# Third expert matrix split one step later into one buffer, with ten raw slots in two rings

## What was changed

The third matrix of expert b is split in the step of b+1, and always into split slot 4 (slot 2 for the last expert); the first and second matrices turn through split slots 0 to 3. There are five split slots and ten raw slots: eight (0, 1, 3, 4, 6, 7, 8, 9) form a ring for first and second matrices, two (2, 5) a ring for third ones. The loads are issued in another order: the third matrix of n, then the first and second of n+4. The first two matrices of expert 2 are loaded ahead of those of expert 1. In the dense stage, the second matrix of expert 0 is split later, and its third matrix no longer there. Some semaphores are shared between the layers, and the load of a layer norm's parameters waits for the third matrix of expert 62.

```diff
-SLOTS = 6
-RAW_SLOTS = 8
+SLOTS = 5
+RAW_SLOTS = 10
+PAIR_SLOTS = 8
...
+    PAIR_AT = (0, 1, 3, 4, 6, 7, 8, 9)
+    SINGLE_AT = (2, 5)
+
     def weight_unit(b, u):
-        k = 3 * (b.c - 3) + u
-        return (k % RAW_SLOTS, k % SLOTS), 3 * b.q + k // RAW_SLOTS + 1
+        if u < 2:
+            k = 2 * (b.c - 3) + u
+            return (PAIR_AT[k % 8], k % 4), 2 * b.q + k // 8 + 1
+        k = b.c - 3
+        split_at = 2 if b.is_last() else 4
+        return (SINGLE_AT[k % 2], split_at), 4 * b.q + k // 2 + 1
...
+                def whole(b):
+                    one(b, 2, first_round)
+                    pair(b.after(4), first_round)
...
+                    pair(step(2), True)
+                    pair(step(1), True)
+                    pair(step(3), True)
+                    one(step(1), 2, True)
...
-            first_expert(1)
             for t in range(1, TILES):
                 tile_hidden_head(l, t)
                 if t + 1 < TILES:
                     dense_silu(t + 1)
             act.wait_ge(s["m1"], TILES)
-            first_expert(2)
-            act.wait_ge(s["m2"], TILES)
-            for u in range(3):
+            first_expert(1)
+            for u in range(2):
                 slots, landed = weight_unit(Step(0, 5), u)
                 heads(slots, landed)
...
-                if valid(0) and not split_early(b):
+                if valid(-1) and not b.after(-1).is_last():
+                    n = b.after(-1)
+                    slot, landed = weight_unit(n, 2)
+                    act.wait_ge(s["m2"], n.times(1))
+                    for piece in range(PIECES):
+                        matrix_head(l, slot, landed, piece)
+                if b.is_last():
                     slot, landed = weight_unit(b, 2)
-                    act.wait_ge(s["m2"], b.times(1, -1))
+                    act.wait_ge(s["m1"], b.times(1))
                     for piece in range(PIECES):
                         matrix_head(l, slot, landed, piece)
```

More of the change, by code:

```diff
@@ L93, in turns, with is_first, is_last @@
         return k * (8 // m) * self.q + k * ((self.c - 4) // m + 1)
+    def is_first(self):
+        return isinstance(self.expert, int) and self.expert == 0
+    def is_last(self):
+        return isinstance(self.expert, int) and self.expert == EXPERTS - 1
     def at(self, n):
@@ L146, in sem @@
         return ctx.enter_context(nc.semaphore(name))
-    raw = sb("raw", [P, SLOTS * UNIT])
+    raw = sb("raw", [P, 6 * UNIT])
+    with nc.sbuf_tensor("wide", [P, 2 * (SLOTS + 1) * UNIT], F32R) as wide:
+        pass
     split = sb("split", [P, 2 * SLOTS * UNIT], F32R)
+    raw_more = sb("raw_more", [P, 2 * UNIT])
     xT = sb("xT", [P, 2, 2, CHUNKS, P], F32R)
@@ L237, in build @@
     wqkv_raw = at(raw, 0, CHUNKS, QKV)
-    wqkv = split[:, :].rearrange("p (s c n) -> p s c n", s=2, c=CHUNKS)
+    wqkv = wide[:, :].rearrange("p (s c n) -> p s c n", s=2, c=CHUNKS)
     wo_raw = at(raw, 0, 3, D)
-    wo = split[:, 4 * UNIT:4 * UNIT + 2 * CHUNKS * D].rearrange("p (s c n) -> p s c n", s=2, c=CHUNKS)
+    wo = wide[:, 4 * UNIT:4 * UNIT + 2 * CHUNKS * D].rearrange("p (s c n) -> p s c n", s=2, c=CHUNKS)
     band_raw = at(raw, 3072, 2 * P)
@@ L249, in build @@
     bo = par[:, 2, :]
-    xT_late = split[:, 10 * UNIT:12 * UNIT].rearrange("p (b s c t) -> p b s c t", b=2, s=2, c=CHUNKS)
+    xT_late = split[:, 6 * UNIT:8 * UNIT].rearrange("p (b s c t) -> p b s c t", b=2, s=2, c=CHUNKS)
     def xT_of(b):
@@ L269, in raw_slot @@
     def raw_slot(slot):
-        if slot < SLOTS:
+        if slot < 6:
             return raw[:, slot * UNIT:(slot + 1) * UNIT]
-        return parf[:, 0:UNIT] if slot == SLOTS else work[:, 864:864 + UNIT]
+        if slot == 6:
+            return parf[:, 0:UNIT]
+        if slot == 7:
+            return work[:, 864:864 + UNIT]
+        return raw_more[:, (slot - 8) * UNIT:(slot - 7) * UNIT]
     def split_slot(slot):
@@ L320, in build @@
     s_moe_const = sem("s_moe_const")
-    per_layer = ("xp", "rows_even", "rows_odd", "logits", "order",
+    per_layer = ("rows_even", "rows_odd", "order",
                  "head", "tail", "xTready", "xhead", "xtail", "m1", "silu", "hidden", "hTready", "hhead",
-                 "htail", "m2", "yout", "entry", "blank", "table", "lists", "index", "over",
+                 "htail", "m2", "yout", "table", "lists", "index", "over",
                  "late_token", "ytail", "combined", "late_out", "summed",
@@ L419, in y_bank, with pair_tails, single_tails, tails @@
         return ps_y_last if late(n) and n.expert == EXPERTS - 1 else ps_y
+    PAIR_AT = (0, 1, 3, 4, 6, 7, 8, 9)
+    SINGLE_AT = (2, 5)
     def weight_unit(b, u):
-        k = 3 * (b.c - 3) + u
-        return (k % RAW_SLOTS, k % SLOTS), 3 * b.q + k // RAW_SLOTS + 1
+        if u < 2:
[4 more added lines that the diff above has]
+        return (SINGLE_AT[k % 2], split_at), 4 * b.q + k // 2 + 1
+    def pair_tails(b, u, piece):
+        return b.times(3 * PIECES, (-17 if b.is_first() else -19) + PIECES * u + piece)
+    def single_tails(b, piece):
+        return b.times(3 * PIECES, (-13 if b.is_last() else -9) + piece)
+    def tails(b, u, piece):
+        return pair_tails(b, u, piece) if u < 2 else single_tails(b, piece)
     block = ctx.enter_context(nc.Block())
@@ L478, in experts, with one @@
         def experts(l):
-            def one(b, u):
+            def one(b, u, exact):
                 (slot, _), _ = weight_unit(b, u)
@@ L487, in one @@
                 for piece in range(PIECES):
-                    if not b.at(1) or u == 2:
-                        sp.wait_ge(S[l]["tail"], b.times(3 * PIECES, PIECES * (u - 16) + piece - 1))
+                    if u == 2:
+                        if b.at(1):
+                            sp.wait_ge(S[l]["tail"], 2 * PIECES + piece + 1)
+                        else:
+                            sp.wait_ge(S[l]["tail"], b.times(3 * PIECES, -21 + piece))
+                    elif b.at(3):
+                        sp.wait_ge(S[l]["tail"], PIECES * u + piece + 1)
+                    elif b.at(4) or not exact:
+                        sp.wait_ge(S[l]["tail"], b.times(3 * PIECES, -41 + PIECES * u + piece))
+                    elif not b.before(4):
+                        sp.wait_ge(S[l]["tail"], b.times(3 * PIECES, -43 + PIECES * u + piece))
@@ L490, in one, with pair, step @@
                     expert_matrix(l, b.expert, u, slot, piece)
+            def pair(b, exact):
+                one(b, 0, exact)
+                one(b, 1, exact)
             def one_round(rnd):
                 base = 8 * rnd
-                if isinstance(rnd, int):
-                    for n in range(1, 8):
-                        for u in range(3):
[L497 to L505, removed]
+                first_round = isinstance(rnd, int)
+                def step(n):
+                    return Step(base, 4 + n, n)
+                def whole(b):
+                    one(b, 2, first_round)
+                    pair(b.after(4), first_round)
+                if first_round:
+                    if l:
+                        sp.wait_ge(s_wo, TILES)
+                    pair(step(2), True)
+                    pair(step(1), True)
+                    pair(step(3), True)
+                    one(step(1), 2, True)
+                    store_sums(l, 0)
+                    load_lists(l, 0)
+                    store_sums(l, 1)
+                    one(step(4), 0, True)
+                    store_sums(l, 2)
+                    store_sums(l, 3)
+                    sp.dma_start(tokens, c["tokens"]).then_inc(once["tokens"], 16)
+                    one(step(4), 1, True)
@@ L506, in one_round @@
                 else:
                     load_lists(l, rnd)
-                with sp.Fori(int(isinstance(rnd, int)), EXPERTS // 8) as q:
-                    for r in range(8):
-                        for u in range(3):
-                            one(Step(base + q, 4 + r, 8 * q + r), u)
-                sp.wait_ge(S[l]["tail"], 3 * PIECES * EXPERTS * (rnd + 1))
+                    pair(step(0), False)
+                    one(step(0), 2, False)
+                    for n in range(1, 4):
+                        pair(step(n), False)
@@ new lines, in one_round @@
+                    one(step(1), 2, False)
+                    pair(step(4), False)
+                pair(step(5), first_round)
+                for n in range(2, 8):
+                    whole(step(n))
+                with sp.Fori(1, EXPERTS // 8 - 1) as q:
+                    for r in range(8):
+                        whole(Step(base + q, 4 + r, 8 * q + r))
+                for n in range(EXPERTS - 8, EXPERTS):
+                    if n + 4 < EXPERTS:
+                        whole(step(n))
+                    else:
+                        one(step(n), 2, first_round)
@@ L514, in one_round @@
+                sp.wait_ge(S[l]["tail"], 3 * PIECES * EXPERTS * (rnd + 1) + (0 if first_round else 3 * PIECES))
```

(55 more changed lines are left out.)

13 lines of the change are left out of this document (5 added, 8 removed).

## The computation

```python
def expert_block(args):
    e, toks, gs = args
    xb = x2[toks]
    hb = jax.nn.silu(xb @ w1[e]) * (xb @ w3[e])
    return (hb @ w2[e]) * gs[:, None]
...
shared = (jax.nn.silu(x2 @ ws1) * (x2 @ ws3)) @ ws2
return routed + shared
```

## Where the time went without the edit

| what | value |
|---|---|
| median of three runs | 1751.6 us |
| the profiled execution's own time | 1756.83 us |
| its span in the trace | 1755.1 us |
| PE (TensorE matmul) busy | 1585.3 us, 90% |
| DVE (VectorE) busy | 1398.9 us, 80% |
| ACT (ScalarE) busy | 1201.0 us, 68% |
| DMA moved | 513.18 MB, mean 292 GB/s |
| mean granted TensorE clock | 0.953 of full speed |

### Its profile

The page is one execution under the profiler, slowest core; times in us unless marked ns, Lnnn a source line. Parts: engine busy times, 40 slices in busy tenths (PEclk is TensorE's granted clock), DMA queues, the critical chain, the costliest instruction groups (busy, mean ns, idle before and its releaser), DMA issues.

```text
span 1755.1 us, 26097 instructions
## 1 busy us (share of the span) xinstructions
PE 1585.3 (90%) x7868; PEld 1164.3 (66%) x7868; DVE 1398.9 (80%) x2112; ACT 1201.0 (68%) x1580; POOL 522.2 (30%) x501
## 2 busy tenths in 40 slices
PE   7779999999999999979889886999999998999995
PEld 7656766666666666657678774776666665666664
DVE  4858988888888888867577585889888887888886
ACT  4327888888888777761255432888888887877783
POOL 1642333332333333211000054233333322333322
PEclk9789999999999999989879988999999999999998
DMA  6678999999999999971030347899999999999994
GB/s 244 210 227 271 364 362 361 372 370 372 367 359 362 354 358 362 333 249 61 20 113 1 127 146 228 281 365 369 374 368 369 369 360 356 354 354 362 350 330 139
DMA packets 154675, 513.18 MB, mean 292 GB/s; under 512 B 28787, under 2 KB 30643, under 8 KB 154560
## 3 DMA queue, kind: packets, MB, share of 16 engines
q1 hardware_dynamic: 122016, 437.55, 66.8%
q0 software_dynamic: 32576, 74.64, 17.1%
HBM read 485.73 MB, written 59.90 MB: 311 GB/s over the span
## 4 chain that ended last, share of the span: by engine, by line
PE 22%; DMA 17%; DVE 9%; issue 5%; ACT 2%; POOL 1%; SPq 0%; ACTq 0%; POOLq 0%; DVEq 0%
PE psum L1568 16%; DMA raw<-in_expert_w 11%; DVE split L1107 5%; DMA work<-in_expert_w 2%; DMA par<-in_expert_w 2%; PE psum L1574 1%; PE psum L1886 1%; DVE xT L1118 1%; POOL table L660 1%; ACT xT L770 1%; PE psum L1859 1%; PE psum L1810 1%; ACT split L764 1%; PE psum L1873 1%; DVE xn L1291 0%
## 5 line engine op out<-in xcount | busy, mean ns | idle before, releaser
L1568 PE MATMUL psum<-split,xT 128*96 128x512 f32 (+1 forms) x3624 | 886.2, 401 | 12.7 <-DVE xn L1141 4.4
L1568 PEld LDWEIGHTS psum<-split,xT 128*96 128x96 f32 (+1 forms) x3624 | 599.8, 169 | 250.3 <-DVE split L1107 15.7
L1107 DVE TENSOR_TENSOR split<-raw,split 128x1024 fp32r<-128x1024 f32 x588 | 693.9, 1219 | 52.2 <-ACT split L764 50.2
L764 ACT ACTIVATE split<-raw 128x1024 fp32r<-128x1024 f32 x588 | 591.9, 1054 | 81.5 <-DMA raw<-in_expert_w 80.7
L703 POOL DMA_INDIRECT sums<-xn,work x124 | 186.3, 1503 | 770.0 <-ACT xn L913 465.4
L1568 PE MATMUL psum<-split,hT 128*96 128x512 f32 (+1 forms) x1584 | 388.2, 393 | 5.4 <-DVE hT L1128 3.2
L1568 PEld LDWEIGHTS psum<-split,hT 128*96 128x96 f32 (+1 forms) x1584 | 257.4, 163 | 113.7 <-DVE hT L1128 3.8
L1118 DVE TENSOR_TENSOR xT<-psum,xT 128x384 fp32r<-128x384 f32 (+1 forms) x280 | 146.2, 564 | 79.4 <-ACT xT L770 79.0
L913 ACT ACTIVATE xn<-psum,work 96x1024 f32<-96x1024 f32 x124 | 137.6, 1110 | 102.7 <-PE psum L1568 102.1
L770 ACT ACTIVATE xT<-psum 128x768 fp32r<-128x768 f32 (+1 forms) x140 | 115.5, 825 | 85.9 <-PE psum L1574 81.4
L673 POOL COPY work<-work 96x1 int32 (+1 forms) x128 | 126.7, 990 | 0.2
(11 more groups left out here) (167 smaller groups left out, 1220.0 us busy)
## 6 DMA issues: line engine op xcount, KB each, us to landing
raw<-in_expert_w SPq DMA_DIRECT2D x576, 512.0 KB, 13.8
par<-in_expert_w SPq DMA_DIRECT2D x96, 512.0 KB
work<-in_expert_w SPq DMA_DIRECT2D x96, 512.0 KB
raw<-in_shared_w SPq DMA_DIRECT2D x12, 512.0 KB, 6.9
raw<-in_attn_wqkv SPq DMA_DIRECT2D x8, 768.0 KB, 7.6
rows<-work POOLq DMA_DIRECT2D x8, 512.0 KB, 3.3
sums<-xn SPq DMA_DIRECT2D x8, 512.0 KB, 7.3
xn<-sums POOLq DMA_DIRECT2D x8, 512.0 KB, 4.8
```

The lines of the kernel that those rows point to most:

```text
L764: act.activation(split_slot(split_at)[:, 0, cols], raw_slot(raw_at)[:, cols], ACT.Copy).then_inc(S[l]["head"], 1)
L1107: dve.tensor_tensor(w[:, 1, cols], raw_slot(slots[0])[:, cols], w[:, 0, cols].bitcast(F32), ALU.subtract).then_inc(S[l]["tail"], 1)
L1568: mm = pe.matmul(out_ap, stationary(a), moving(b), start=first and k == 0, stop=last and k == len(PASSES) - 1)
```

## Expected

The prediction took the weight stream to bound the kernel late in each expert stretch. Terms -3.4 + 3.4 + 4.2 - 1.6 give 2.6 us a layer, 5 us in all, less about 1 us: 1755.5 us, range 1741 to 1764.

## Measured

New time over old: 1.0036, so close to no change.

The changed kernel takes 1757.9 us, the median of seven runs (1751.59 to 1761.1), against 1750.57 us (1748.71 to 1753.26) for the kernel before. The ratio is 1.0036, with a 95% interval of 1.0019 to 1.0053: slower by 7.3 us.

What follows compares the result with a forecast made beforehand.

Steps and rivals of the forecast that it cites:

- The weight stream sets the pace late in a stretch: Late in each expert stretch: DMA share 1.03 at 361 GB/s, 10.3 us a step, about 3.4 us of stream per matrix.
- 4.2 us more from landing to product: Saturated expert steps: from the awaited matrix's landing to the next first product about 8 us instead of 3.8, 4.2 us more.
- The awaited matrix stands one place later, 3.4 us: Expert steps: the awaited third matrix of the expert before stands one place later in the load order, costing 3.4 us.
- The stream is one matrix further ahead, 3.4 us: While slots limit the loads: the stream is one matrix further ahead, saving about 3.4 us a layer.
- the split slot fewer: Slots limiting the loads: split slots fall by one against two more raw slots, leaving the stream one matrix ahead.
- The last two steps run at 9.5 us instead of 10.3, 1.6 us back: End of a layer: the last three third matrices follow closely, so two steps run faster, 1.6 us back.
- The lighter dense stage gives about 1 us: Dense stage: being lighter, it takes about 1 us off the kernel's predicted loss.
- both slots would count in full and resident matrices hide the wait (1742 us): Strongest opposite case: idle DMA in dense stages, 4.2 us wait hidden, 2 x -5 us; faster by over 0.2%: chance 0.28.

## Afterwards

### Why the prediction was right, and which of its terms were not

The forecast was 1755.5 us against 1751.6 us, 3.9 us slower, because a landed matrix is turned into products later. Measured was 7.3 us slower (3.3 to 9.3): 1757.9 against 1750.57 us.

The main cause is that a landed matrix is turned into products later, by 4.5 us. Where the stream of weights sets the pace, late in a stretch of experts, the step now waits for the third matrix of the expert before. It is split first in the step, with all six pieces (half matrices) of the step, the silu and the transposes still to come: 8.4 us from its landing to the next first product, against 3.9 us when it waited for the second matrix, whose split came last. In the kernel before, with nothing changed but the order of the loads, so that the third matrix landed last and was still split first, the same way was 8.4 us and the time rose by 20.8 us; that edit also put the stream back by 1.1 and 0.8 MiB by expert 8, so not all of the 20.8 us is the wait. With the stream of weights made a quarter lighter, so that nothing waits for a landing, the changed kernel was 3.6 us faster than the kernel before with the same edit (1686.9 against 1690.5 us).

Near the end of the stretches the terms can be read one by one. The first product of expert 61 starts 5.5 us later than before in both layers, counted from the silu of expert 0: 3.1 and 3.7 us because it waits for the 186th matrix of the stream and not for the 185th, 4.6 and 4.5 us because the way from the landing to the product is longer, and 2.2 and 2.7 us less because the same matrix lands earlier. No run changed the wait alone. With the third matrix loaded last and also split last, in the kernel before, the wait was 4.7 us, but each matrix held its slot longer, the stream fell back by 3.0 and 3.3 MiB, and the time was 1777.0 us.

Point by point:

- "The weight stream sets the pace late in a stretch": right. The lighter stream brought the late steps from about 10.3 to 9.53 us in both kernels.
- "4.2 us more from landing to product": right; 4.5 us.
- "The awaited matrix stands one place later, 3.4 us": it is the third matrix of expert b-1 in step b, and in the new order every matrix of the pairs up to b+2 is ahead of it. One place was 3.1 and 3.7 us at expert 61, as forecast. This is read from the landings; no run isolates it.
- "The stream is one matrix further ahead, 3.4 us": right in sign, and too large. At expert 61 the same matrix landed 2.2 and 2.7 us earlier. By the silu of expert 8 it was 1.0 and 1.5 MiB further, since the DMA share of the first eight steps in layer 1 rose from 0.93 to 1.00. With two of the added slots left empty the changed kernel took 1769.1 us, 11.2 us more, and 18 us more than the kernel before. By expert 8 it was 1.5 and 1.2 MiB behind the kernel before, so two raw slots gave 2.5 and 2.7 MiB and the rest of the change took 1.5 and 1.2 back. That the rest comes from the split slot fewer, as the forecast had it, no run shows.
- "The last two steps run at 9.5 us instead of 10.3, 1.6 us back": wrong. From expert 56 to 63 the kernel before took 69.5 and 69.7 us and the changed one 69.3 and 70.7 us. The last two steps did take 9.4 and 9.5 us after, but before they took 9.1 to 9.5 us too, so there was nothing to win. (Over experts 56 to 63 a step took 9.9 us in the mean before.) The stream did end earlier, DMA share 0.87 instead of 1.03 from 1660 to 1700 us; up to 1689.8 us the steps still waited for it, and behind that no longer.
- "The lighter dense stage gives about 1 us": too small. With the lighter stream the stretches of experts were 0.8 us longer in sum and the kernel 3.6 us faster, so about 4.4 us came from outside them. They are the start of layer 0's experts, 6.7 us earlier, less 1.6 us at the change of layers and 0.9 us at the end.

The errors lie on opposite sides. The two terms that were taken off a stretch's loss, lead and last steps, were too large by about 1 and by 1.6 us a layer, which made the forecast too low; the dense stage made it 3.4 us too high in all. The stretches lost 4.0 and 5.6 us where 2.6 us each had been forecast, and that 1757.9 us came so near the forecast 1755.5 us owes something to luck.

One term was not in the forecast at all, TensorE's clock. In the kernel before the granted clock fell to half for 27 us in all within the stretches of experts, in the changed one never; one such fall accounts for the 1.5 us by which layer 0 lost less than layer 1 (4.0 against 5.6 us). What the change gained by it in all was not measured, and no run tested what makes the clock fall.

The stretches' loss with the 4.4 us taken off is 5.1 us, and the timed runs say 7.3 us; the interval covers both. That both slots would count in full and resident matrices hide the wait (1742 us) did not happen. The second matrix now lands 22.5 us ahead of the first product that uses it, but the third still lands 8.4 us ahead of one, and the later of the two decides.

### What to carry to other kernels

When transfers set the pace, look at what a step does between the landing of the matrix it waits for and the next big product, and look whether what lands last can be processed last; a kernel that splits first what lands last pays the whole chain of the step. More buffers buy lead only while the computing still holds the stream back, and holding a buffer longer, by using its content later, gives that lead away again: with the third matrix landing last, splitting it last took 1777.0 us, and splitting it first 1771.9 us. Compare both, in us: one buffer is worth about one transfer, here 3.4 us once a stretch, not once a step.

### What the runs showed of the hardware

The stream's rate in the saturated part isn't constant: before and after, in both layers, all DMA queues together moved 0.352 to 0.353 MiB per us between experts 16 and 24 and 0.339 to 0.345 between experts 32 and 56, and the steps grew with it, to 10.2 to 10.6 us. Nothing here tells why. It means that a step's price in the saturated part is no constant, and that stretches are to be compared at the same experts.

The steadier wait went with a steadier TensorE clock. In the kernel before, between experts 8 and 63, the matmuls stood still for more than 1.4 us at a time twelve times, for up to 3.9 us, and eight times (three in layer 0, five in layer 1) the granted clock fell to 0.5, the lower of its two levels, 1.2 and not 2.4 GHz, each time within 2.0 us of the end of such a stop. In the changed kernel no stop in these stretches was over 0.84 us, and the clock stayed at 1.0. All timed executions say the same of the mean granted clock: 0.951 to 0.957 for the kernel before, 0.961 to 0.964 for the changed one. With two slots left empty in the changed kernel, and with the load order alone changed in the kernel before, no stop was over 1.4 us and the clock fell once in the two together; with four slots left empty, where the second matrix is awaited again, the stops lasted up to 3.1 us and it fell nine times. That the stops make the clock fall is not shown by this. The first product of expert 61 and that of expert 62 in layer 0, in the kernel before:

```profile
736.30 7.31 PE L1568 MATMUL psum<-split,xT 128*96 128x512 f32 x24 [0.18 <-DVE split L1107]
...
746.98 5.74 PE L1568 MATMUL psum<-split,xT 128*96 128x512 f32 x24
```
